# A four-phase convolution, its norm on VectorE, and a longer overlap of attention and output projection in an encoder layer on eight cores

**Trace summary.** How to read it: one execution, slowest core, us unless ns; L and a number is a source line. 1 busy time by engine, 2 the same in 40 slices (tenths; PEclk the granted TensorE clock), 3 DMA queues, 4 the chain that set the end, 5 groups by cost and what they waited for, 6 DMA issues and landing times.

```text
span 2387.7 us, 50090 instructions; the slowest of 8 cores (2372.1 to 2387.7 us)
## 1 busy us (share of the span) xinstructions
PE 1760.8 (74%) x18166; PEld 962.0 (40%) x18166; DVE 1075.6 (45%) x2054; ACT 1439.0 (60%) x1742; POOL 363.4 (15%) x245
## 2 busy tenths in 40 slices
PE   1655555688829585697888978989988889975665
PEld 1444333357616463363333434434434334432222
DVE  2645443513122343205777245665245665245763
ACT  2656555466527465686666667778777778742320
POOL 1223332202044433002000011000002000002000
PEclk9877777689869787758999999999998999987898
DMA  9722320354952341262222631213531212542236
GB/s 226 202 85 85 124 65 27 66 73 55 110 94 73 106 110 43 77 186 76 67 72 76 190 112 51 61 54 89 160 114 49 61 55 76 163 128 72 80 106 194
DMA packets 121520, 233.60 MB, mean 98 GB/s; under 512 B 9600, under 2 KB 65184, under 8 KB 120260
## 3 DMA queue, kind: packets, MB, share of 16 engines
q1 hardware_dynamic: 104052, 185.27, 26.3%
q0 software_dynamic: 17232, 45.13, 10.8%
HBM read 236.16 MB, written 34.09 MB: 113 GB/s over the span
## 4 chain that ended last, share of the span: by engine, by line
PE 46%; DVE 17%; DMA 11%; ACT 10%; issue 7%; POOL 6%; DVEq 1%; SPq 1%; ACTq 0%; POOLq 0%; PEldq 0%; PEld 0%
PE ps L876 11%; PE ps L863 10%; PE ps L1107 10%; PE ps L1129 6%; DMA arena<-x_rot 4%; DMA arena<-w_dn_p 3%; PE ps L915 2%; ACT arena L1765 2%; DMA arena<-w_o_p 2%; ACT arena L1859 2%; PE ps L778 2%; POOL arena L632 2%; DVE arena L1636 1%; DVE arena L1638 1%; ACT arena L2002 1%
## 5 line engine op out<-in xcount | busy, mean ns | idle before, releaser
L1859 ACT ACTIVATE arena<-ps 128x1024 bf16<-128x1024 f32 x1024 | 1011.5, 1027 | 326.7 <-PE ps L863 320.1
L863 PE MATMUL ps<-arena 64*128 64x512 bf16 x2048 | 435.0, 420 | 242.6 <-ACT arena L1859 236.7
L876 PE MATMUL ps<-arena 128*128 128x65 bf16 x8192 | 461.9, 203 | 27.8 <-DVE arena L1352 23.0
L876 PEld LDWEIGHTS ps<-arena 128*128 128x128 bf16 x8192 | 332.3, 102 | 294.0 <-issue 294.0
L1107 PE MATMUL ps<-arena 128*128 128x512 bf16 x1408 | 377.4, 398 | 45.8 <-DVE arena L1638 43.2
L863 PEld LDWEIGHTS ps<-arena 64*128 64x128 bf16 x2048 | 103.0, 94 | 491.5 <-issue 464.0
L1736 ACT ACTIVATE arena<-arena 128x8 f32<-128x8 f32 (+5 forms) x127 | 38.2, 300 | 287.7 <-DVE arena L1187 100.1
L1129 PE MATMUL ps<-arena 128*128 128x512 bf16 x704 | 180.6, 386 | 22.3 <-DVE arena L1672 15.2
L1107 PEld LDWEIGHTS ps<-arena 128*128 128x128 bf16 x1408 | 121.9, 101 | 173.6 <-issue 88.1
L719 POOL DMA_DIRECT2D out<-arena x16 | 8.8, 547 | 1089.4 <-DVE arena L1691 1089.4
L778 PE MATMUL ps<-arena 128*128 128x128 bf16 x512 | 56.2, 308 | 133.8 <-DVE arena L1285 81.3
(11 more groups left out here) (142 smaller groups left out, 1873.9 us busy)
## 6 DMA issues: line engine op xcount, KB each, us to landing
arena<-wup_s SPq DMA_DIRECT2D x220, 256.0 KB, 2.6
arena<-wdn_s SPq DMA_DIRECT2D x176, 256.0 KB, 3.3
arena<-x_rot SPq DMA_DIRECT2D x32, 1024.0 KB, 10.6
wup_s<-w_up_p POOLq DMA_DIRECT2D x4, 2816.0 KB, 70.8
arena<-w_dn_p SPq DMA_DIRECT2D x22, 512.0 KB, 4.3
arena<-w_ada_p POOLq DMA_DIRECT2D x8, 1024.0 KB, 13.0
arena<-x_rot SPq DMA_DIRECT2D x16, 512.0 KB, 3.7
x_s<-arena POOLq DMA_DIRECT2D x16, 512.0 KB, 3.0
```

Of the source, the lines that this page charges most:

```text
L863: mm = e.matmul(ps[:, 2 * (G % 2) + kv, :], lhsT=kT[hp, kt * 128:(kt + 1) * 128], rhs=qT[hp, qb, :], start=True, stop=True)
L876: mm = e.matmul(ps[:, 4 + kv, j * 65:(j + 1) * 65], lhsT=P[G % NP][:, kv, j * 128:(j + 1) * 128], rhs=Vx[:, kt, kv, :], start=(kt == 0 and ...
L1859: e.activation(out=P[G % NP], in_=ps[:, 2 * (G % 2):2 * (G % 2) + 2, :], func=AF.Exp, scale=0.125).then_inc(S("exp_rdy"), 1)
```

**Timings so far.**

| | us |
|---|---|
| median of 3 runs | 2390.61 (2390.40 to 2390.84) |
| the profiled execution | 2389.55 |
| its span, from first to last instruction (core 5, the slowest) | 2387.7 |
| the other cores' spans | 2372.1 to 2384.8 |
| TensorE busy on matmuls | 1760.8 (74%) |
| ScalarE busy | 1439.0 (60%) |
| VectorE busy | 1075.6 (45%) |
| GpSimd busy | 363.4 (15%) |

**Reference program.**

```
u = adaln_modulate(x, shift1, scale1)
q, k, v, glu = split(u @ w_in)                       # 512, 128, 128, 1024 columns
q, k = rope(rms_norm(q)), rope(rms_norm(k))          # 8 query heads, 2 key heads of 64
attn = rms_norm(gqa_attention(q, k, v))              # over all 8192 keys
a, g = split(glu)
h = depthwise_conv(a * sigmoid(g), width 31) + bias  # 512 channels
h = silu(layer_norm(h)) @ w_conv_pw2
h = rms_norm(h, per group of 64)
x = layer_norm(ALPHA * x + gate1 * (concat(attn, h) @ w_o))
u = adaln_modulate(x, shift2, scale2)
val, gt = split(depthwise_conv(u @ w_up, width 3))   # 2 x 2816 columns
x = layer_norm(ALPHA * x + gate2 * ((gelu(gt) * val) @ w_down))
```

**Change tried.**

**Convolution in four phases.** The GLU result goes into a new layout `Hq`: on the partitions four phases of time (n mod 4) times 32 channels, for 16 channel groups, and along the row time divided by four. A filter matrix for one of 9 shifts then holds all taps between the four input phases and four output phases of 32 channels, so that one matmul yields 128 positions of four rows each, and a chunk of 32 channels takes 9 matmuls. A group takes 144 of 128 x 128 x 128 in place of 496, the two extra rows 128 in place of 124: 704 in place of 2108. The filter matrices are made by four broadcast products on VectorE from a new input `ws` of 608 columns, loaded by SP at the end of the projection stage. An A phase has 8 ticks in place of 16, group 4 four ticks as before with more matmuls, and `CONV_TICKS` falls from 128 to 98.

VectorE writes the GLU product by phase into a double buffer `hg`, in two instructions, and SP moves it to `Hq` with 16 small DMAs for each pair of GLU halves (32 partitions, 2 x 128 values each); the halo takes 32.

**The convolution's norm.** GpSimd's `affine` is gone. VectorE does it in two passes a row group: (h - mean) * gain, then times the inverse deviation plus shift. Statistics of all four row groups stand behind the last evacuation of a group.

**The projection stage's order.** Statistics are for p + 2 in place of p + 3 and stand between the key's and the query's head products; ScalarE's inverse deviations, the query's, and TensorE's late transposes are moved accordingly. The squares and one rope product have one buffer in place of two. GpSimd issues the four casts of w_up behind its key products of positions 3, 6, 9 and 12.

**The last quarter.** Its ticks grow by 13 (`EARLY`), which run the output projection of the last block's first three row groups; the fourth's transpose stands alone behind the last item. From that use on, six banks are taken in turn (6 and 7 and the scores' four).

```diff
@@ ticks, uses, banks
-    return {"A": 4 * n, "B": n + 1, ...
+    return {"A": 2 * n, "B": n + 1, ...
...
+        EARLY = 1 + 4 * 3
+        TAIL0 = USE[("aT", 3, 3)]
+        TAILB = (6 + TAIL0 % 2, 7 - TAIL0 % 2, 0, 1, 2, 3)
         def bank(u):
-            return 6 + u % 2
+            return 6 + u % 2 if u < TAIL0 else TAILB[(u - TAIL0) % 6]
...
             def take(u):
-                if u >= 2:
-                    e.wait_ge(S(f"bk{u % 2}"), u // 2)
+                if u < TAIL0 + 2:
+                    if u >= 2:
+                        e.wait_ge(S(bank_sem(u - 2)), bank_count(u - 2))
+                elif u < TAIL0 + 6:
+                    e.wait_ge(S("exp_rdy"), NITEM)
+                else:
+                    e.wait_ge(S(bank_sem(u - 6)), bank_count(u - 6))
                 return bank(u)
@@ SP, projection stage
+            def shuffle(q, i):
+                u = GUNIT[(q, i)]
+                if i % 2 == 0 or (q == HALO and i == 1):
+                    return
+                e.wait_ge(S("glu_h"), u + 1)
+                H4 = Hq.rearrange("p (i cc) n -> p i cc n", i=4)
+                for cc in range(4):
+                    for p in range(4):
...
+                            e.dma_start(out=H4[dst, i - 1:i + 1, cc, n0:n0 + 128], in_=hg[v % 2][src, :, p, :]).then_inc(S(f"h_mv{v % 2}"), 16)
...
                 if p + 2 < NPOS:
                     load_x(p + 2)
                 if p + 1 < NPOS and p + 1 != HALO:
                     load_rope(p + 1)
+                if p >= 1:
+                    for k in GS[p - 1]:
+                        shuffle(*k)
...
             stage_end(e, "sp", 1)
+            e.dma_start(out=ws, in_=ws_d).then_inc(S("ws_in"), 16)
@@ GpSimd
             for r in range(NRU):
                 rope_pool(r)
+                for i in range(4):
+                    if r == KUNIT[(3, 6, 9, 12)[i]]:
+                        cast_wup(i)
...
-                        if ph == "A" and k == 0 and c >= 1:
-                            affine(c - 1)
...
-                                cast_wup(2 * (c - 6))
-                                cast_wup(2 * (c - 6) + 1)
@@ TensorE
-                for j in range(31):
-                    mm = e.matmul(ps[:n, bk, i * 128:(i + 1) * 128], lhsT=Hp[:, i, c0 + j:c0 + j + n], rhs=dg[:, i, j, :], start=(j == 0), stop=(j == 30))
+                for gg in range(4 * part // parts, 4 * (part + 1) // parts):
+                    g = 4 * k + gg
+                    shifts = range(1, 9) if c == 4 else range(9)
+                    for s in shifts:
+                        n0 = s - 1 if c == 4 else 128 * c + s
+                        mm = e.matmul(ps[:n, bk, :].rearrange("p (q gg c) -> p q gg c", q=4, gg=4)[:, :, gg, :], lhsT=Hq[:, g, n0:n0 + n], rhs=dg[:, g, s, :], start=(s == shifts[0]), stop=(s == 8))
...
-            for w in range(1, 4):
+            for w in range(1, 3):
                 window(w, ffn_ticks(w - 1), ffn(w - 1))
+            last = ffn(3)
+            window(3, ffn_ticks(2) + EARLY, itertools.chain(ffn(2), itertools.islice(last, EARLY)))
@@ VectorE, a position of the projection stage
                     rope_kg(r)
+                    flush_out(r - 1)
                     rope_t1(r)
                     rope_ms(r)
                 flush_out(sum(1 for x_ in RPOS if x_ < p))
+                if p + 2 < NPOS:
+                    stats(p + 2)
                 for k in QS[p]:
...
+                    if k == QS[p][0] and p + 2 < NPOS:
+                        offset(p + 2)
...
                 if p + 1 < NPOS:
                     uT_evac(p + 1)
-                if p + 3 < NPOS:
-                    stats(p + 3)
@@ VectorE, filter matrices, norm
-            for i in range(4):
-                for j in range(31):
-                    dd = e.tensor_scalar_mul(out=dg[:, i, j, :], in0=ident, scalar1=vcol(V_DW + 31 * i + j))
+            e.wait_ge(S("ws_in"), 16)
+            for k in range(4):
+                e.tensor_tensor(out=dg[:, 4 * k:4 * k + 4, :, :].rearrange("p g s (q c) -> p (g s q) c", c=32),
+                                in0=ws[:, 144 * k:144 * (k + 1)].unsqueeze(2).broadcast_to([128, 144, 32]),
+                                in1=ws[:, 576:608].unsqueeze(1).broadcast_to([128, 144, 32]), op=ALU.mult).then_inc(S("dg_rdy"), 1)
...
+                for q in conv_qs(c):
+                    mine(e.scalar_tensor_tensor(out=hc[:n, q, :], in0=hc[:n, q, :], scalar=cmv[:n, q, 0:1], in1=cbc[:n, 0, :], op0=ALU.subtract, op1=ALU.mult))
+                wait_mine()
+                for q in conv_qs(c):
+                    e.scalar_tensor_tensor(out=hc[:n, q, :], in0=hc[:n, q, :], scalar=crs[:n, q:q + 1], in1=cbc[:n, 1, :], op0=ALU.mult, op1=ALU.add).then_inc(S("cv_b"), 1)
```

More of the change, by code:

```diff
@@ L1 @@
 import contextlib
+import itertools
 import numpy as np
@@ L112, in number_uses @@
         elif ph == "A":
-            for t in range(n):
-                put("cv", c, t)
+            for k in range(4):
+                put("cv", c, k)
         elif ph == "B":
@@ L213, in build_program @@
         uT_all = AR.alloc([3, 8, 512], BF16)
-        r_sq = [AR.alloc([8, 64], F32) for _ in range(2)]
+        r_sq = AR.alloc([8, 64], F32)
+        r_t2 = AR.alloc([8, 64], F32)
         r_kg = [AR.alloc([8, 64], F32) for _ in range(2)]
@@ L228, in build_program @@
         hx = AR.alloc([32], F32)
+        hg = [AR.alloc([2, 4, 128], BF16) for _ in range(2)]
+        hgx = AR.alloc([4, 4, 8], BF16)
         st6 = AR.alloc([4, 2, 6], F32)
@@ L377, in build_program @@
         TBANK = (0, 1, 7, 0)
+        NGP = len(GU) // 2
+        HMV = [[256 * sum(1 for x_ in range(v) if x_ % 2 == b and GU[2 * x_][0] != HALO) for b in range(2)] for v in range(NGP + 1)]
         def uT(p):
@@ L633, in fold_one @@
                 fold[0] += 1
-            def affine(c):
-                if c == 0:
-                    e.wait_ge(S("cbc_rdy"), 1)
-                n = 2 if c == 4 else 128
-                for t in range(conv_nt(c)):
-                    i = 4 * c + t
-                    row = 4 if c == 4 else t
-                    e.wait_ge(S("cv_zn"), i + 1)
-                    e.tensor_tensor(out=hc[:n, row, :], in0=hc[:n, row, :], in1=cbc[:n, 0, :], op=ALU.mult).then_inc(S("cv_g"), 1)
-                    e.wait_ge(S("cv_g"), i + 1)
-                    e.tensor_tensor(out=hc[:n, row, :], in0=hc[:n, row, :], in1=cbc[:n, 1, :], op=ALU.add).then_inc(S("cv_b"), 1)
             def job_conv():
@@ L1428, in conv_out @@
             def conv_out(c):
-                n = 2 if c == 4 else 128
+                n = conv_rows(c)
                 e.wait_ge(S("cv_r2"), c + 1)
-                for t in range(conv_nt(c)):
-                    row = 4 if c == 4 else t
-                    e.tensor_tensor(out=cb[:n, row, :].rearrange("p (u d) -> p u d", u=8), in0=th[:n, row, :].rearrange("p (u d) -> p u d", u=8),
-                                    in1=hms[:n, row, :].unsqueeze(2).broadcast_to([n, 8, 64]), op=ALU.mult).then_inc(S("cv_out"), 1)
@@ L1716, in ffn @@
                 yield from job_dn(w)
-            for w in range(1, 4):
+            for w in range(1, 3):
                 window(w, ffn_ticks(w - 1), ffn(w - 1))
+            last = ffn(3)
+            window(3, ffn_ticks(2) + EARLY, itertools.chain(ffn(2), itertools.islice(last, EARLY)))
             att_out(NQB - 1)
-            for _ in ffn(3):
+            for _ in last:
                 pass
```

349 lines of the change are left out of this document (209 added, 140 removed).

**After the run.** New time over old: 0.954, so faster.

| | before | after |
|---|---|---|
| median of 4 runs, us | 2390.73 (2390.40 to 2393.66) | 2281.82 (2276.87 to 2286.68) |
| ratio, 95% interval | | 0.954 [0.951, 0.957] |
| profiled execution, us | 2389.55 | 2285.97 |
| its span (slowest core) | 2387.7 (core 5) | 2284.3 (core 4) |

The kernel is 109 us faster; 138 were forecast. To place the difference, the span is cut at three marks: the first exponential, the first projection matmul of the second quarter, and the last exponential. Some executions run at a lower clock on one die and take longer; no time or ratio here is of one of these. The table gives the median over the eight cores of the profiled execution, for every kernel of this study (the three later quarters differ by up to 20 us between the cores of one execution, so small changes there are not read).

The account below looks back on a forecast made before the run. A wait was taken to bound the first quarter, TensorE the later ones. From 2389.55 us: 4 less, 5 more, 107 less, 12 more, 32, 6 and 6 less give 2251.6; median 2253 us, range 2200 to 2312.

Parts of the forecast that it names:

- The order of the projection stage: Projection stage: statistics move into VectorE's wait for ScalarE and rows of x get more time; 54 us less.
- The casts: Projection stage: w_up casts delay rows of x; 16 us each behind positions 3 and 9, 7 behind 6, 14 behind 12; 50 more.
- The shuffles: Projection stage: 160 small DMAs on SP's queue; lower end, taken, costs nothing; upper end 1.8 us each, 29 a pair.
- Rival 4: Projection stage: every shuffle holds SP's queue 1.8 us, 147 us more, slower than before at 2400; chance 0.04.
- The GLU product in two pieces: Projection stage: reading with a stride of four costs 0.2 us, between nothing and one more pass of 0.68 us.
- The first quarter: First attention quarter with the convolution: start 5 us more, then 107 less, to 422 from 529.
- rival 1: First quarter: GpSimd's weight folds become the bound and it ends 36 us sooner; about 2212 us; chance 0.12.
- Last quarter and tail: Last attention quarter 12 us more for the added ticks; tail 32, 6 and 6 us less.
- the early blocks: Three output projection blocks move into the last quarter: 12 us more there, 32 less in the tail.
- the banks: Tail: six banks let TensorE run ahead, 6 us less in the up-projection and 6 in the down-projection.
- Rival 2: Projection stage: casts are hidden, as x needs only 10.6 us and DMA engines idle; 50 us go, 2203; chance 0.10.
- Rival 3: First quarter: a quarter of the 98 convolution ticks run at half clock, 67 us lost for 20; 2300; chance 0.16.

**Why the forecast came out 29 us too low.**

- **The order of the projection stage: this step failed.** The forecast had 54 us: three periods of four positions at 16.2, and 5 for the last positions. The run of the order alone gave 40, by the starts of the K products (medians over the cores) 2, 12 and 12 in the three periods and 14 behind them. Late x brought some 9 where it was late, but not in the first period; a GLU position brought 1.9 for 2.6, the others nothing, where 1 us each was taken. And the position of 34.7 us in the earlier trace rows is position 12, behind the three periods; it falls to 19.2 us, as in the new order the statistics in it are those of the small halo group (2 bn_stats in place of 8).
- **The casts** were sized at 50 us and cost 49: in the change against the run without them. The forecast's reason, that they hold x and not the bytes as such, held. Its four prices add up to 53, not to the 50 that it took, and did not all hold: on the slowest core those behind 3 and 9 cost 18.5 each for 16, the one behind 12 cost 16 for 14, the one behind 6 nothing for 7.
- **The shuffles** take SP 0.60 us each and land after 1.9, so they overlap, and the lower end taken was right. The Trainium skill, "DMA: Bandwidth & Descriptors", section "Anatomy of one DMA", with its fixed 2.0 us beside each DMA (fitted there to DMAs that GpSimd issues), agrees with the landing of 1.9. Rival 4 needed them one behind the other, and fell. They stand ahead of a load of x for some 11 us, which without a cast is hidden. With one, their last packets wait beside it and x behind them, which the forecast did not see.
- **The GLU product in two pieces: this step failed too.** It was priced at 0.2 us, with an upper end of 0.7. It takes 0.83 + 0.37 against 0.69, 0.5 more in each of 16 halves: 8 us by this sum, and the stage without a cast in it (413.1) has 7.5 over the order alone (405.6). That the product lies on the path is shown: a GLU position (medians over the cores) takes 23.8 us in the order alone, 24.7 with two pieces, and 27.3 with the one pass of 2.43 us. That it is all of the 7.5 is not: some 4 of them lie behind position 12, where the halo's shuffles and the single buffers may have a part, and no run takes these apart. The stage: 40 less, 49 more, 8 more, 17 in all; the forecast had 4 less. That is 21 of the 29 us. Of the other 8, 1 is in the first quarter and 3 in the later ones; 4 lie between these medians over the cores and the times of the slowest core.
- **The first quarter** was to lose 102 with its start and lost 101. The four-phase convolution with both other parts undone brought 31 us (532 to 501); the forecast's terms for it (64 less, 25 less 16, 20 and 5 more) sum to 30. GpSimd's waits, less those on VectorE, were forecast at 72, and the two parts that remove them brought 70 (501 to 431). But they do not share this as a sum: moving the casts first gives 56 and then the norm 14, moving the norm first 62 and then the casts 8. The last fold ends at 837.4 us, 67 before the quarter does (some 45 forecast, 40 with its store), so rival 1 fell; with the casts back in the quarter 11 are left.
- **Last quarter and tail**: 12 more forecast, 15 measured; 44 less forecast, 44 measured. That the 44 came out is luck, as the terms were off in opposite directions: the early blocks 25 for 32, the banks 21 for 12 (taken apart, they make 46). The first up-projection comes 33.4 us after the last attention matmul, where 26 were forecast. The banks were priced from VectorE's idle of 18.5 us; what fell with them is TensorE's wait for the taps, from 42.4 us to 20.2.
- **Rival 2** (casts hidden, 2203) was no rule of the chip but a matter of place: with three of the casts in the gaps, and the fourth in the first quarter, their cost is gone. **Rival 3** (a lower clock throughout) is not what happened: the quarter took 431 us, where this rival has some 474. The clock granted in it is 0.79, against 0.82 before, with 55 us of waits for scores where 29 and the 20 for clock were counted.

**What to carry to other kernels.**

A long transfer moved into a stage with idle DMA engines must fit between two loads that the stage waits for: here the time to the next load on the other queue, 30 us or 1 us, made it free or cost 18 of its 29 us. When an engine's lateness has two causes in series, price them together: here removing either gave 62 or 56 us of the 70 for both, and a step priced by "its" wait counts the other's too. A new data layout has to be paid by one engine's access with a stride: look for which one can bear it before choosing.

**What the runs showed of the hardware.**

The price of a stride was unexpected, and differs by engine and side. VectorE reading f32 at a stride of four, one operand from SBUF and one from PSUM, took 0.83 us for 384 columns, where 512 in order take 0.69; writing bf16 256 bytes apart took 2.43 us (median of 16) for 512. The Trainium skill, "Advanced Engine Details and Errata", section "Memory Cachelines", states that SBUF has lines of 16 bytes and keeps its full rate while at least two accesses fall on each, and that PSUM has lines of 8. The two VectorE rows agree: each access is on a line of its own. TensorE's strided read does not: bf16 columns 8 bytes apart are two to a line, which by that rule would be free, and the 32 matmuls took 14.6 us instead of 8.7. Here the measurement decides.
